# Paired gate-and-up weight transfers and a new order of layer-norm turns and routing in a one-core decoder-layer kernel

## The chip, the cores and the metric

The kernel runs on one core of a Trainium2 chip. The metric is device time in microseconds (us) of one execution. The engines are named as the profile names them: PE is TensorE's matmul side and PEld its weight loads, DVE is VectorE, ACT is ScalarE, POOL is GpSimd, SP is SyncE, which here does nothing but wait for semaphores and issue transfers.

## What is computed

One layer of a hybrid decoder on 512 tokens of width 1024, all in float32. Cut to what matters here:

```
z = x @ W_in
A = sparse attention over the top 128 keys of an indexer        # 512 wide
B = mLSTM matrix memory, causal                                 # 512 wide
x = LN(alpha*x + concat(A, B) @ W_out)                          # first layer norm
group = argmax(softmax(x @ rg_w + rg_b))                        # 4 groups of 8 experts
top 2 experts of that group per token, weights normalised
ffn = sum over chosen experts of (silu(x @ gate) * (x @ up) * weight) @ down
x = LN(alpha*x + ffn)                                           # second layer norm
out = x + sigmoid(x @ ple_gate) * (p @ ple_proj)
```

There are 32 experts. Each has a gate and an up matrix of 1024x256 and a down matrix of 256x1024, 3 MB in all, and every expert's weights are read once: 96 MB.

## The kernel before, in words

**Front part (0 to about 304 us).** Projections, attention and mLSTM, then the product with w_out, written as three fp32r products per term (lines 1874 to 1876). It is not touched.

**After w_out (lines 2153 to 2169).** TensorE runs `token_major` for tiles 2 and 3 (a tile is 128 tokens). DVE makes the layer norm of each tile and counts in `s_ln`. `turn_first(t)` (line 2144) transposes tile t in two halves of 4 blocks into two PSUM banks, ACT copies each half to SBUF (line 1086) and counts in `s_x1v`. `route(t)` (line 2135) waits for both halves of its tile and multiplies them with the router's 36 columns. The order is written out by hand: turn 0, turn 1, route 0, turn 2, route 1, route 2, turn 3, route 3. Behind it stand 25 `idle_products` (line 2164), whose result nobody reads, and then `places()` (line 2171), which counts the tokens of each expert from `chosen`, the routing that DVE makes from the logits.

**Sorting the experts.** DVE ranks the experts by load and writes `order`. The first five in `order`'s fixed list (letter F in `PLACES`, experts 0 to 4) are loaded before the routing is known. The other 27 (`LOADS`) are loaded in the order that the ranking gives: `order` holds their numbers, read by SP with `value_load` (line 608).

**Expert part.** There are 41 items; an item is up to 64 tokens of one expert (15 of the items are small, up to 32 tokens). For each item POOL gathers token rows from DRAM (`x_got`, four buffers), TensorE turns them (line 2207), multiplies with gate and up (`gate_up`, line 2210, or `gate_up_small`, line 2222), DVE and ACT make the hidden rows, TensorE turns these (lines 2265, 2241) and multiplies with down (`down`, line 2267, or `down_small`, line 2244), and POOL scatters the result to `pair_dram` (lines 835, 842). TensorE's order is gate_up(T), hidden turn (T-1), token turn (T+1), down(T-1).

**Weights in SBUF.** An expert's 6144 floats on a partition are three pieces of 2048 (`GW`; 8 KB a partition, 1 MB a piece): q 0 and 1 are gate and up together for half of the input rows each, q 2 is down. `pieces` (lines 289 to 295) gives six slots of three pieces. Pieces 0 and 1 of a slot lie side by side in SBUF and in DRAM in all six. Every piece has a semaphore of its own, `s_ew[slot][q]`. `SLOT`, `BEHIND` and `LAST` are fixed at build time: a sorted expert goes into the slot of the expert `BEHIND[n]`, once TensorE is done with that one's last item. Expert positions 1, 3 and 4 of the order (the first of `LOADS`) use slots 5, 0 and 5 again.

**SP's queue around the change (lines 602 to 629).** For each sorted expert SP waits for `s_gu >= 2*LAST+1`, loads piece 0, waits for `s_gu >= 2*LAST+2`, loads piece 1, then waits for the down product of the slot of the expert before and loads that expert's piece 2. `s_gu` grows by one at the end of each half of gate_up. Behind the last expert SP issues `pT`, `ple_proj` and two pieces of `ple_gate` (lines 623 to 627), for which nothing but slot space is needed. Then it waits until all scatters have landed and loads the pairs of expert outputs (line 674) for the second layer norm. `run` on TensorE (lines 2277 to 2306) waits for each piece with `s_ew[s][q]`. The branch for more than the expected number of tokens per expert (`general_blocks`) isn't taken with these inputs.

Of the kernel before, what the change touches and what calls it, by code (L numbers as in the profile page):

```python
# [34 lines left out]
GW = 2048  # L35
EW = 3 * GW
SLOTS = 4
# [61 lines left out]
def hybrid_layer(nc, d, out, x1_dram, pair_dram, row_dram):  # L99
    ctx = ExitStack()  # L100
    with ctx:
# [395 lines left out]
        def landed_later(first, e, s):  # L497

            return arrived(first + e, s % LATER, LATER) + 16 * USED[s % LATER]

        def arrived(T, par, ring):

            return 16 // ring * (T - par) + 16
# [14 lines left out]
        def _(sp):  # L518
# [50 lines left out]
            def load(e, s, q):  # L569
                src = d["w_exp"][bass.ds(e, 1), :, q * GW:(q + 1) * GW].rearrange("a p c -> p (a c)")  # L570
                sp.dma_start(pieces[s][q], src).then_inc(s_ew[s][q], 16)

            def first_items():
                sp.wait_ge(s_olo, 2)
                for q in range(3):
                    load(0, 0, q)
                for q in range(3):
                    if q:
                        sp.wait_ge(s_olo, 2 + q)
                    load(1, 1, q)  # L580
                sp.wait_ge(s_yt, HM)
                load(SLOTS, SLOTS, 2)

                def store(t):
                    sp.wait_ge(s_ln, 2 * t + (3 if t == NT - 1 else 2))
                    sp.dma_start(x1_dram[t * P:(t + 1) * P, :], mine[:, t, :]).then_inc(s_x1d, 16)


                store(0)
                sp.dma_start(ln_rows, d["ln2_gb"]).then_inc(s_lnw2, 16)  # L590
                sp.wait_ge(s_wo, 2)
                load(2, 2, 2)
                store(1)
                load(3, 3, 2)
                sp.wait_ge(s_wot, 2 * NT)
                load(2, 2, 0)
                store(2)
                load(2, 2, 1)
                load(3, 3, 0)
                store(3)  # L600
                load(3, 3, 1)
                load(SLOTS, SLOTS, 1)
                sp.wait_ge(s_rp, NT)
                load(SLOTS, SLOTS, 0)
                sp.wait_ge(s_rows, 3)
                before = None
                for i, n in enumerate(LOADS):
                    e = sp.value_load(order[0:1, ORDER[n]:ORDER[n] + 1], min_val=0, max_val=NE - 1)
                    for q in range(2):
                        if BEHIND[n] is not None:  # L610
                            sp.wait_ge(s_gu, 2 * LAST[BEHIND[n]] + q + 1)
                        load(e, SLOT[n], q)
                    if BEHIND[n] is None:
                        load(e, SLOT[n], 2)
                    elif BEHIND[LOADS[i - 1]] is not None:
                        sp.wait_ge(s_dn, LAST[BEHIND[LOADS[i - 1]]] + 1)
                        load(before, SLOT[LOADS[i - 1]], 2)
                    before = e
                sp.wait_ge(s_dn, LAST[BEHIND[NE - 1]] + 1)
                load(before, SLOT[NE - 1], 2)  # L620

                sp.wait_ge(s_gu, 2 * LAST[AWAY[RINGS - 1]] + 2)
                sp.dma_start(p_raw, d["pT"]).then_inc(s_pr, 16)
                sp.dma_start(proj_raw, d["ple_proj"]).then_inc(s_pr, 16)
                for q in range(2):
                    sp.wait_ge(s_gu, 2 * LAST[AWAY[SLOTS]] + q + 1)
                    sp.dma_start(gate_raw[q], d["ple_gate"][q, :, :]).then_inc(s_quarter[q], 16)
# [1241 lines left out]
        def _(pe):  # L1869
# [285 lines left out]
                token_major(3, t, 3).then_inc(s_wot, 1)  # L2155
            turn_first(0)
            turn_first(1)
            route(0)
            turn_first(2)
            route(1)  # L2160
            route(2)
            turn_first(3)
            route(3)
            def idle_products(o, m, count):

# [41 lines left out]
                    mm = t_.transpose(bank[2 + s % 2][:, c * P:(c + 1) * P], x_got[s][:, c * P:(c + 1) * P], ident[:, :])  # L2207
                mm.then_inc(s_xt, 1)

            def gate_up(T, par, full, s, q0=0, q1=2):  # L2210
                pe.wait_ge(s_xv, T + 1)
                for q in range(q0, q1):
                    pe.wait_ge(s_ew[s][q], full)
                    for c in range(4):
                        at_ = c * P + q * SEATS
                        for f in range(2):
                            mm = t_.matmul(gu_bank[par][f * SEATS:(f + 1) * SEATS, 0:2 * P], xt[par][:, at_:at_ + SEATS],  # L2217
                                           expert_rows(s, q)[:, c, f * 2 * P:(f + 1) * 2 * P],
                                           start=q == 0 and c == 0, stop=q == 1 and c == 3)
                    mm.then_inc(s_gu, 1)  # L2220

            def gate_up_small(T, par, full, s):

                pe.wait_ge(s_xv, T + 1)
                for q in range(2):
                    pe.wait_ge(s_ew[s][q], full)
                    for c in range(4):
                        at_ = (c % 2) * P + (2 * q + c // 2) * HALF
                        for j in range(4):
                            cols = expert_rows(s, q)[:, c, (j % 2) * 2 * P:(j % 2 + 1) * 2 * P]  # L2230
                            cols = cols.rearrange("p (w d) -> p w d", w=2)[:, :, (j // 2) * SEATS:(j // 2 + 1) * SEATS]
                            o = gu_bank[par][j * HALF:(j + 1) * HALF, 0:P].rearrange("p (w d) -> p w d", w=2)
                            mm = t_.matmul(o, xt[par][:, at_:at_ + HALF], cols, start=q == 0 and c == 0,  # L2233
                                           stop=q == 1 and c == 3)
                    mm.then_inc(s_gu, 1)
# [41 lines left out]
            def run(b, base, first):  # L2277
                if isinstance(b, int):
                    tables(4, FIXED)
                    idle_products(bank[3], a_lo[:, 7, :], 24)  # L2280
                    tables(TB_FIXED + 3, REST)
                    idle_products(bank[3], a_lo[:, 7, :], 4)
                    turn_tokens(0, 0)
                    small_tables()
                    for T in range(ITEMS):
                        if T == ITEMS - 6:
                            fullest = over_any(pe)
                        n = ITEM[T][0]
                        if T:
                            (gate_up_small if IS_SMALL[T] else gate_up)(T, T % 2, landed(n), SLOT[n])  # L2290
                            (turn_hidden_small if IS_SMALL[T - 1] else turn_hidden)(T - 1)
                        else:
                            gate_up(T, T % 2, landed(n), SLOT[n], 0, 1)
                            turn_tokens(T + 1, (T + 1) % 4, 2 if IS_SMALL[T + 1] else 4)
                            gate_up(T, T % 2, landed(n), SLOT[n], 1, 2)
                        if 0 < T < ITEMS - 1:
                            turn_tokens(T + 1, (T + 1) % 4, 2 if IS_SMALL[T + 1] else 4)
                        if T:
                            n = ITEM[T - 1][0]
                            (down_small if IS_SMALL[T - 1] else down)(T - 1, (T - 1) % 2, landed(n), SLOT[n])  # L2300
                        if 0 <= T - SPREAD < 4:
                            spread_norm(T - SPREAD)
                    (turn_hidden_small if IS_SMALL[-1] else turn_hidden)(ITEMS - 1)
                    (down_small if IS_SMALL[-1] else down)(ITEMS - 1, (ITEMS - 1) % 2, landed(NE - 1), SLOT[NE - 1])
                    pe.wait_ge(s_outa, ITEMS)
                    return fullest
                tables(TB_FIXED + TB_REST + TB_BLOCK * (b - 1) + 4, NE)
                turn_tokens(base, 0)

                def step(e, s, known):  # L2310
                    gate_up(base + e, s % 2, landed_later(first, e, s), s % LATER)
                    if known != 0:
                        turn_hidden(base + e - 1)
                    if known != NE - 1:
                        turn_tokens(base + e + 1, (s + 1) % 4)
                    if known != 0:
                        down(base + e - 1, 1 - s % 2, landed_later(first, e - 1, (s - 1) % SLOTS), (s - 1) % LATER)

                block_items(pe, step)
                turn_hidden(base + NE - 1)  # L2320
                down(base + NE - 1, 1, landed_later(first, NE - 1, SLOTS - 1), LATER - 1)
                wait_count(pe, s_outa, base + NE)
# [121 lines left out]
```

## Time and profile before

| | |
|---|---|
| median of 3 runs | 644.41 us (643.32 to 645.87) |
| the profiled execution itself | 646.8 us |
| its span, first to last instruction | 645.0 us |
| PE busy | 608.4 us, 94% |
| DVE, ACT, POOL busy | 355.5, 176.5, 167.9 us |
| granted TensorE clock, mean | 0.972 |
| DMA | 151.33 MB in 30013 packets |
| of these, issued by SP (queue q1) | 142.10 MB, 55.4% of 16 engines over the span |
| w_exp transfers | 96 of 1024 KB, 19 to 25 us from issue to landing in the median |

How to read it: "busy" is time in which an engine executed, waits not counted. A granted clock of 1.00 is 2.4 GHz, 0.50 is 1.2 GHz. "DMA share" is the mean busy share of the core's 16 DMA engines; it can pass 1 a little because packets overlap. The chain of waits is followed back from the last instruction; its piece "issue" is time for which the profile shows no releaser, and with a wait for several semaphores that can be a transfer.

### The profile page before, as it was taken

To read this page: it belongs to the slowest core of one execution; us is meant where nothing else is said; L and a number is where in the kernel's file an instruction comes from. 1 tells how busy PE (TensorE), PEld (TensorE's weight loads), DVE (VectorE), ACT (ScalarE), POOL (GpSimd) and SP (SyncE) were. 2 spreads that over 40 slices of the span, in tenths; PEclk is the share of its full clock that TensorE was granted. 3 is DMA by queue.
4 is the path that set the end of the run, shared out by engine and by line. 5 is a ranking of instruction groups with operands and counts; after the bars stand their busy time and mean duration, and the time that the engine had idled before them with its cause. 6 is when DMAs were issued, how large, how long until landed. Compare 5 with 4: busy or idle time off the path is not lost.

```text
span 645.0 us, 11780 instructions
## 1 busy us (share of the span) xinstructions
PE 608.4 (94%) x4601; PEld 444.9 (69%) x4601; DVE 355.5 (55%) x854; ACT 176.5 (27%) x348; POOL 167.9 (26%) x187
## 2 busy tenths in 40 slices
PE   6999999899999997999999999996799999987997
PEld 5867989687887796888875555554555565544885
DVE  6779999778979586768472122211111111129855
ACT  4565133345325234400101111110111111234321
POOL 2427373001001001341223333342323333110100
PEclk8999999999999998999699999997989999989999
DMA  6621515004001400189959999999999999968003
GB/s 219 226 67 50 196 33 196 17 34 179 2 2 39 173 2 7 60 335 422 424 199 362 376 418 416 419 416 419 415 418 416 417 416 416 423 257 362 1 2 133
DMA packets 30013, 151.33 MB, mean 235 GB/s; under 512 B 6076, under 2 KB 6540, under 8 KB 16000
## 3 DMA queue, kind: packets, MB, share of 16 engines
q1 hardware_dynamic: 24352, 142.10, 55.4%
q0 software_dynamic: 5600, 8.42, 3.6%
q8 instruction: 38, 0.62, 0.4%
q14 instruction: 23, 0.19, 0.1%
HBM read 146.67 MB, written 12.98 MB: 248 GB/s over the span
## 4 chain that ended last, share of the span: by engine, by line
PE 62%; DVE 9%; DMA 7%; issue 4%; ACT 1%; POOL 1%; SPq 0%; DVEq 0%; ACTq 0%
PE bank L2217 13%; PE bank L1874 8%; PE bank L1875 8%; PE bank L1876 8%; PE bank L2273 7%; DMA rows_x<-in_ple_gate_dram 4%; PE bank L2233 3%; DMA raw<-in_w_exp_dram 3%; PE bank L2167 2%; PE bank L2207 2%; PE bank L2250 2%; PE bank L2140 1%; PE bank L1997 1%; PE bank L1969 1%; DVE res L1351 1%
## 5 line engine op out<-in xcount | busy, mean ns | idle before, releaser
L1776 DVE COPY rows_x<-bank 128x128 f32<-128x128 f32 (+1 forms) x41 | 11.0, 267 | 177.2 <-PE bank L2265 100.1
L1874 PE MATMUL bank<-w_hi,a_hi 128*128 128x384 f32 (+1 forms) x240 | 88.4, 368 | 1.7 <-DVE a_lo L1533 1.7
L1875 PE MATMUL bank<-w_lo,a_hi 128*128 128x384 f32 (+1 forms) x240 | 86.8, 362 | 0.0
L1876 PE MATMUL bank<-w_hi,a_lo 128*128 128x384 f32 (+1 forms) x240 | 86.8, 362 | 0.0
L1874 PE MATMUL bank<-a_hi,w_hi 128*128 128x512 f32 x160 | 64.9, 405 | 3.4 <-DVE a_lo L1185 2.2
L1876 PE MATMUL bank<-a_hi,w_lo 128*128 128x512 f32 x160 | 63.2, 395 | 0.0
L1875 PE MATMUL bank<-a_lo,w_hi 128*128 128x512 f32 x160 | 62.9, 393 | 0.0
L842 POOL DMA_INDIRECT pair_dram<-rows_x,row_put x26 | 26.4, 1015 | 101.6 <-ACT rows_x L1102 101.6
L1874 PEld LDWEIGHTS bank<-w_hi,a_hi 128*128 128x128 f32 x240 | 45.6, 190 | 7.3 <-DVE a_lo L1533 2.1
L2217 PE MATMUL bank<-raw,rows_x 128*64 128x256 f32 x416 | 48.5, 385 | 1.0 <-DVE rows_x L1745 0.5
L1876 PEld LDWEIGHTS bank<-w_hi,a_lo 128*128 128x128 f32 x240 | 45.3, 189 | 4.4
L1875 PEld LDWEIGHTS bank<-w_lo,a_hi 128*128 128x128 f32 x240 | 45.4, 189 | 4.3
L1102 ACT ACTIVATE rows_x<-bank 128x512 f32<-128x512 f32 (+1 forms) x41 | 21.3, 519 | 94.5 <-PE bank L2273 72.8
L2217 PEld LDWEIGHTS bank<-raw,rows_x 128*64 128x64 f32 x416 | 30.1, 139 | 21.6 <-issue 6.4
L1097 ACT ACTIVATE pa<-bank 128x128 f32<-128x128 f32 (+1 forms) x41 | 10.7, 260 | 114.4 <-PE bank L2217 93.8
L1874 PEld LDWEIGHTS bank<-a_hi,w_hi 128*128 128x128 f32 x160 | 30.5, 191 | 12.6 <-DVE a_lo L1185 2.6
L715 POOL TENSOR_TENSOR w_lo<-raw,w_hi 128x1024 fp32r<-128x1024 f32 x12 | 30.1, 2520 | 30.7 <-ACT w_hi L900 30.7
L1876 PEld LDWEIGHTS bank<-a_hi,w_lo 128*128 128x128 f32 x160 | 30.3, 190 | 6.7
L1875 PEld LDWEIGHTS bank<-a_lo,w_hi 128*128 128x128 f32 x160 | 30.5, 191 | 5.9
L824 POOL DMA_INDIRECT y<-x_dram,row_got x26 | 26.8, 1031 | 29.0 <-DVE row_put L1695 21.4
L742 POOL TENSOR_TENSOR small<-small 128x4 f32<-128x4 f32 x4 | 4.4, 1102 | 111.0 <-DVE small L1394 111.0
L2273 PE MATMUL bank<-raw,rows_x 128*64 128x512 f32 x104 | 26.9, 641 | 5.6 <-issue 5.1
(303 smaller groups left out, 1121.8 us busy)
## 6 DMA issues: line engine op xcount, KB each, us to landing
raw<-in_w_exp_dram SPq DMA_DIRECT2D x45, 1024.0 KB, 20.2
slots<-in_w_exp_dram SPq DMA_DIRECT2D x24, 1024.0 KB, 23.2
pa<-in_w_exp_dram SPq DMA_DIRECT2D x21, 1024.0 KB, 19.1
raw<-in_w_in_dram SPq DMA_DIRECT2D x19, 512.0 KB, 4.0
raw<-in_w_wide_dram SPq DMA_DIRECT2D x4, 1536.0 KB, 7.6
raw<-in_w_out_dram SPq DMA_DIRECT2D x4, 1024.0 KB, 7.8
rows_x<-in_w_exp_dram SPq DMA_DIRECT2D x4, 1024.0 KB, 18.8
raw<-pair_dram SPq DMA_DIRECT2D x8, 512.0 KB, 8.9
```

Of the source, the lines that this page charges most:

```text
L715: g.tensor_tensor(ring(w_lo, i), raw[:, r * PW:(r + 1) * PW], ring(w_hi, i).bitcast(F32), ALU.subtract).then_inc(s_wlo, 1)
L824: g.indirect_dma_start(out=x_got[s], out_offset=None, in_=x1_halves, in_offset=bass.IndirectOffsetOnAxis(ap=row_got[:, c:c + 1], axis=0), ...
L842: g.indirect_dma_start(out=pair_halves, out_offset=bass.IndirectOffsetOnAxis(ap=row_put[:, c:c + 1], axis=0), in_=y_out[s], in_offset=None ...
L1102: a.activation(y_out[s][:, 0:width], bank[4 + s % 2][:, 0:width], ACT.Copy).then_inc(s_outa, 1)
L1874: t_.matmul(o, lh, rh, start=first, stop=False)
L1875: t_.matmul(o, lh, rl, start=False, stop=False)
L1876: return t_.matmul(o, ll, rh, start=False, stop=last)
L2167: t_.matmul(o[:, :], m[:, 0:P], m, start=True, stop=True)
L2207: mm = t_.transpose(bank[2 + s % 2][:, c * P:(c + 1) * P], x_got[s][:, c * P:(c + 1) * P], ident[:, :])
L2217: mm = t_.matmul(gu_bank[par][f * SEATS:(f + 1) * SEATS, 0:2 * P], xt[par][:, at_:at_ + SEATS], expert_rows(s, q)[:, c, f * 2 * P:(f + 1) ...
L2233: mm = t_.matmul(o, xt[par][:, at_:at_ + HALF], cols, start=q == 0 and c == 0, stop=q == 1 and c == 3)
L2273: mm = t_.matmul(bank[4 + par][half * SEATS:(half + 1) * SEATS, :], ht[:, f * SEATS:(f + 1) * SEATS], expert_rows(s, 2)[:, 2 * half + f, : ...
```

## The change

Three things in the code. First, `load_pair` takes the place of two calls of `load` for each of the 27 sorted experts: one transfer of 2 MB, 16 KB on a partition, behind the second of the two waits, which counts on the semaphore of piece 0. The down pieces, the five fixed experts and the `ple` weights are loaded as before. Second, TensorE waits once for the pair before gate_up; items of the five fixed experts still wait for each piece. Third, TensorE's order after w_out is turn 0, 1, 2, route 0, 1, turn 3, route 2, 3. The branch that isn't taken gets wait values that fit the new counts.

```
             def load_pair(e, s):
                 both = {0: raw[:, 0:2 * GW], 1: raw[:, EW:EW + 2 * GW], 2: slots[:, 0:2 * GW], 3: slots[:, EW:EW + 2 * GW],
                         SLOTS: rows_x[:, spare:spare + 2 * GW], SLOTS + 1: pa[:, 0:2 * GW]}[s]
                 src = d["w_exp"][bass.ds(e, 1), :, 0:2 * GW].rearrange("a p c -> p (a c)")
                 sp.dma_start(both, src).then_inc(s_ew[s][0], 16)
```

```diff
@@ -606,10 +616,9 @@
                     e = sp.value_load(order[0:1, ORDER[n]:ORDER[n] + 1], min_val=0, max_val=NE - 1)
-                    for q in range(2):
-                        if BEHIND[n] is not None:
-                            sp.wait_ge(s_gu, 2 * LAST[BEHIND[n]] + q + 1)
-                        load(e, SLOT[n], q)
+                    if BEHIND[n] is not None:
+                        sp.wait_ge(s_gu, 2 * LAST[BEHIND[n]] + 2)
+                    load_pair(e, SLOT[n])
                     if BEHIND[n] is None:
                         load(e, SLOT[n], 2)
@@ -2155,11 +2164,11 @@
             turn_first(0)
             turn_first(1)
+            turn_first(2)
             route(0)
-            turn_first(2)
             route(1)
+            turn_first(3)
             route(2)
-            turn_first(3)
             route(3)
@@ -2207,10 +2216,13 @@
-            def gate_up(T, par, full, s, q0=0, q1=2):
+            def gate_up(T, par, full, s, q0=0, q1=2, paired=True, up=0):
                 pe.wait_ge(s_xv, T + 1)
                 for q in range(q0, q1):
-                    pe.wait_ge(s_ew[s][q], full)
+                    if paired:
+                        pe.wait_ge(s_ew[s][0], full)
+                    else:
+                        pe.wait_ge(s_ew[s][q], up if q else full)
@@ -2222,8 +2234,8 @@
             def gate_up_small(T, par, full, s):
                 pe.wait_ge(s_xv, T + 1)
+                pe.wait_ge(s_ew[s][0], full)
                 for q in range(2):
-                    pe.wait_ge(s_ew[s][q], full)
@@ -2287,12 +2299,15 @@
                         if T:
-                            (gate_up_small if IS_SMALL[T] else gate_up)(T, T % 2, landed(n), SLOT[n])
+                            if PLACES[n] == "F":
+                                gate_up(T, T % 2, landed(n), SLOT[n], 0, 2, False, landed(n))
+                            else:
+                                (gate_up_small if IS_SMALL[T] else gate_up)(T, T % 2, landed(n), SLOT[n])
```

## Rows read from the trace of the kernel before

**Rows 1.** Windows on PE, 467 to 568 us: length, PE busy, clock, DMA share, GB/s.
```profile
467.00:568.00 101.00, 99.13 (x1105) 0.97 1.02 417
```

**Rows 2.** Chain of waits, after w_out: start us, length us, what.
```profile
304.45 1.75 PE bank L2148 x16
306.19 1.90 PE bank L2140 x16
...
309.00 3.69 PE bank L2140 x32
312.69 1.77 PE bank L2148 x8
314.48 0.61 ACT rows_x L1086
315.13 3.63 PE bank L2140 x16
318.76 7.54 PE bank L2167 x25
326.30 0.26 PE bank L2177 x10
```

**Rows 3.** Chain of waits, expert part and what follows it.
```profile
414.09 18.58 DMA raw<-in_w_exp_dram
...
438.80 4.99 issue
...
463.25 4.31 issue
...
550.03 27.71 DMA rows_x<-in_ple_gate_dram
...
581.92 1.29 DVE res L1829
```

**Rows 4.** Windows of 1 us on PE, around two changes of the clock.
```profile
312.00:313.00 1.00, 1.00 (x8) 0.58 0.95 397
...
322.00:323.00 1.00, 1.00 (x5) 0.80 1.05 442
```

**Rows 5.** Timeline, 300 to 342 us: start, length, engine, line, operation.
```profile
304.05 1.27 DVE L1527 SCALAR_TENSOR_TENSOR res<-res,small,pa 128x1024 f32<-128x1024 f32 x1
...
308.78 1.41 DVE L1549 SCALAR_TENSOR_TENSOR res<-res,small,pa 128x512 f32<-128x512 f32 x2 [0.52 <-POOL small L808]
...
324.36 0.29 DVE L1633 TENSOR_TENSOR chosen<-pa 128x128 bf16<-128x128 f32 x1
```

**Rows 6.** Timeline of SP, the first transfers of sorted experts.
```profile
334.87 1.42 SPq L571 DMA_DIRECT2D pa<-in_w_exp_dram  x3
344.56 2.05 SPq L571 DMA_DIRECT2D raw<-in_w_exp_dram  x2
349.89 1.20 SPq L571 DMA_DIRECT2D pa<-in_w_exp_dram  x2
```

**Rows 7.** A window of 1 us on all engines; last columns clock, DMA share, GB/s.
```profile
346.00:347.00 1.00, 0.83 (x7) 0.51 (x7) 0.61 (x3) 0.28 (x1) 0.00 (x0) 1.00 0.65 215
```

**Rows 8.** Windows on PE while packets of one size ran: 12 KB, 4 KB, 8 KB.
```profile
69.00:72.00 3.00, 3.00 (x20) 1.00 1.01 427
277.00:281.00 4.00, 4.00 (x20) 1.00 1.03 415
293.00:297.00 4.00, 4.00 (x19) 1.00 1.01 426
```

**Rows 9.** Timeline on POOL and SP, the last scatter, the first pair load.
```profile
571.36 0.98 POOL L835 DMA_INDIRECT pair_dram<-rows_x,row_put  x1 [0.68 <-issue]
...
578.06 0.81 SPq L674 DMA_DIRECT2D raw<-pair_dram  x2
```

**Rows 10.** DMA queues, 467 to 560 us: packets, MB, share of 16 engines.
```profile
q1 hardware_dynamic: 4962, 36.14, 93.5%
...
q8 instruction: 8, 0.13, 0.6%
```

More of the change, by code:

```diff
@@ L499, in landed_later, with landed_up @@
             return arrived(first + e, s % LATER, LATER) + 16 * USED[s % LATER]
+        def landed_up(full, s):
+            return full - 16 * (USED[s % LATER] - 1)
         def arrived(T, par, ring):
@@ L2289, in run @@
                         if T:
-                            (gate_up_small if IS_SMALL[T] else gate_up)(T, T % 2, landed(n), SLOT[n])
+                            if PLACES[n] == "F":
+                                gate_up(T, T % 2, landed(n), SLOT[n], 0, 2, False, landed(n))
+                            else:
+                                (gate_up_small if IS_SMALL[T] else gate_up)(T, T % 2, landed(n), SLOT[n])
                             (turn_hidden_small if IS_SMALL[T - 1] else turn_hidden)(T - 1)
                         else:
-                            gate_up(T, T % 2, landed(n), SLOT[n], 0, 1)
+                            gate_up(T, T % 2, landed(n), SLOT[n], 0, 1, False, landed(n))
                             turn_tokens(T + 1, (T + 1) % 4, 2 if IS_SMALL[T + 1] else 4)
-                            gate_up(T, T % 2, landed(n), SLOT[n], 1, 2)
+                            gate_up(T, T % 2, landed(n), SLOT[n], 1, 2, False, landed(n))
                         if 0 < T < ITEMS - 1:
@@ L2310, in step @@
                 def step(e, s, known):
-                    gate_up(base + e, s % 2, landed_later(first, e, s), s % LATER)
+                    full = landed_later(first, e, s)
+                    gate_up(base + e, s % 2, full, s % LATER, 0, 2, False, landed_up(full, s))
                     if known != 0:
```

## The prediction

> **What bounds the kernel now.** Read the stretches apart. From 338 us on TensorE works through 41 items while the DMA engines bring 81 MB of sorted weights behind them. A window over the last 101 us of it shows both full [rows 1]: PE busy for 99.13 us, DMA share 1.02 at 417 GB/s. So the chain of waits has to say which ends last. In [rows 3] it sits on a weight transfer until 414.09 + 18.58 = 432.67 us, then twice on "issue" pieces of 4.99 and 4.31 us in front of a down product, which end at 443.79 and 467.56. A pause without a named releaser, in front of a product that waits for weights, on an engine that does nothing else, I read as a landing that came late. After 467.56 PE runs almost without a pause for a hundred us: its end hangs on the landing at 467.5, and not on later ones. The last row but one is the transfer stream itself, whose last piece (ple_gate) lands at 577.74. So two ends race. Path A: landing at 467.5, then PE's fixed work, then the last scatter, issued at 571.36 and landed when SP can issue the pair load at 578.06 [rows 9]. Path B: the stream, 577.74, then two passes over the gate weights. They meet in the layer norm at 581.92 [rows 3]. Both hang on when the stream of sorted experts starts, on holes in it, and on its rate. That start hangs on the routing, [rows 2]: after w_out one chain through PE, turns and routes, 25 idle products, then the counting at 326.30.
>
> **Part 1: the order of turns and routes.** No work is added or removed: 4 turns and 4 routes. Before, route 3 had to wait for ACT's copy of tile 3's second half, 314.48 to 315.13: 0.65 us [rows 2]. In the new order route 2 stands between turn 3 and route 3. It takes half of the 3.69 us of x32, 1.85 us, at full clock and twice that at half, and covers the copy of 0.61 us. The new waits: turn 2 comes at 304.45 + 1.75 = 306.2, and its layer norm ended at 304.05 + 1.27 = 305.32; turn 3 comes after three turns (2.65 us) and two routes (3.75 us), at 310.85, and its layer norm ended at 308.78 + 1.41 = 310.19 [rows 5]. Neither waits, the second by 0.66 us only. Saved: 0.65 us, if the clock does as before. The price of that "if": the granted clock fell to half at about 312.2 and rose again at about 322.4 [rows 4]. The last route took 3.63 us for 16 products, the first 1.90 [rows 2], the 25 idle products 7.54. Before the fall PE had run mostly route products of 36 columns with turns between. With the fall at the same moment the same sum of work is left behind it, and only the 0.65 us goes. The idle products end at 326.30, `chosen` at 324.36 + 0.29 = 324.65, so PE is the later one and gives the whole 0.65 us on to the counting, the sorting, SP's first sorted transfer at 334.87 [rows 6] and the first items. What hides it: nothing; the DMA engines stood idle just then, so the stream starts earlier by as much.
>
> **Part 2: one wait instead of two.** Piece 0 now waits for the second half of gate_up too. Queued behind that wait is all of SP's list. Where 20 us of transfers are in flight (the table has 19 to 25 us from issue to landing; the last row of the chain 27.71 [rows 3]), it costs nothing; that backlog is the cover. At the start there is none. SP issued three pieces (3.1 MB, 7.4 us at 425 GB/s) at 334.87, the next at 344.56 and the one after at 344.56 + 2.05 - 0.33 = 346.28 [rows 6]; I take 0.33 us for an issue. The share had already dipped to 0.65 in 346:347 [rows 7]: data of the transfer issued at 344.56 came just when the three had ended. With the pair the issue moves to 346.28: a hole of 1.72 us in the stream. Bounds: 1.2 (the end of the three may lie behind by a little, so that some is covered; a gain is excluded, since nothing is issued earlier) and 1.9 (a longer set-up of a 2 MB transfer); I take 1.7, the difference of the two issues, since the dip shows no reserve. The next pair moves from 349.89 to 349.89 + 1.20 - 0.33 = 350.76, behind 2 MB that then runs until about 353: covered. Later waits are covered more deeply still. Issuing costs SP 27 x 0.33 us less, all in waits.
>
> TensorE in turn waits for a whole pair. Where it was starved, at 432.67, it would begin with the first half only then, 1.75 us later; the pause of 4.99 us that follows absorbs this, since its end is a landing [rows 3]. The second such place lies before the pause of 4.31 us. After 467.56 PE is full [rows 1], so the landings are ahead of it, and nothing is added.
>
> **Part 3: packets of 16 KB.** No packet of weights of that size runs before. Rows of one size [rows 8]: 4 KB 415 GB/s, 8 KB 426 (424 over longer stretches), 12 KB 427. A packet on one of 16 engines so takes 4096 x 16 / 415 = 158 ns and 8192 x 16 / 425 = 308 ns. If time is a constant plus a slope, the constant is 2 x 158 - 308 = 8 ns; a packet of 16 KB is 608 ns instead of 616, and a pair (8 of them on an engine) gains 8 x 8 = 64 ns. The 12 KB row supports a gain this small and no larger. By 467.5 the pairs of 15 experts have landed: -1.0 us; by the end 27: -1.7 us. Bounds: 0 (the packets are cut at 8 KB again) and, if the rate rose to 435 GB/s for two thirds of the bytes, -1.9 us by 467.5.
>
> **The sum**, against the profiled execution (646.8 us, span 645.0; 2.4 us above the median). Path A: -0.65 + 1.7 - 1.0 = +0.05 us. Path B: -0.65 + 1.7 - 1.7 = -0.65 us. The later decides, A: no change, 644.41 + 0.05 = 644.5 us. A run of this kernel can tell about 0.5%, 3.2 us, from no change.
>
> **The rivals.**
>
> (a) **The clock keeps up, or falls later: faster.** With three turns in a row the work before the fall is denser at first, and turn 3 comes 1.9 us earlier between the routes. If it doesn't fall, route 3 ends at 310.85 + 0.90 + 3.75 = 315.5, the 25 products take 25 x 0.235 = 5.9 us more and end at 321.4, and `chosen` (5.9 us behind route 3) at the same time. That is 4.9 us less than 326.30, in place of 0.65: 640.2 us. A fall only after route 3 gives about 4: 641. For it: a clock that stood at 1.00 through turn and route in turn from 304 to 312, and the spread of 2.5 us between three runs of the same kernel, about such a step. Against: routes 2 and 3 still stand together, as long as the stretch before which it fell. Chance 0.27.
>
> (b) **The clock falls earlier: slower.** Routes 0 and 1 now also stand together, from 307.1. Each us of full-clock work that slips behind the fall costs one us. A fall at 309.5 instead of 312.2 leaves 6.0 us of work behind it, which end at 321.5; with the idle products at half clock for some us, they end near 329: +2.7 against before, with the hole 647.5 to 648 us. It decides if the fall comes before about 311.5. Chance 0.12.
>
> (c) **No gain of the packets,** since a transfer of 16 KB a partition is cut at 8 KB: A is +1.05, 645.5 us. For it: 426 against 427 GB/s. Chance 0.13.
>
> (d) **Packets of 16 KB are slow.** The only ones of that size are instruction fetches: 0.6% of 16 x 93 us for 8 packets is 1.1 us each, where an 8 KB packet of q1 takes about 0.31 [rows 10]. Weights at that pace would take 0.5 us more a packet, 27 x 8 x 0.5 = 108 us: 750 us. Against: those fetches come alone, from another queue, and 12 KB packets kept 427 GB/s. Chance 0.02.
>
> (e) **Each transfer has a fixed cost in the queue,** which 27 fewer save. The rows leave little for it: 1 MB transfers moved 426 GB/s and 1.5 MB ones 427 [rows 8], 2.461 against 2.456 us a MB, a third of a transfer apart: 0.02 us a transfer, 0.5 us in all, 644.0 us. Chance 0.02. The Trainium skill (DMA: Bandwidth & Descriptors, Anatomy of one DMA) gives a DMA about 2 us of fixed cost plus its bytes over 436 GB/s, by which 27 fewer would give 54 us if it were paid one after another; the trace disagrees for a full queue, as 2.46 us a MB has no room for it.
>
> **How the numbers follow.** My forecast has 0.44. The forecast, (c) and (e) lie within 0.5%, (a) mostly beyond it on the fast side, (b) about half on the slow side, and some of (a) and (b) stay within. Faster 0.25, same 0.65, slower 0.10. The range goes from 640.0, where (a) ends, to 648.0, where (b) ends. Without the clock's cases it is 643.5 to 645.7: the hole's 1.2 to 1.9 and the rate's 0 to -1.9.
>
> **What would show each step.** Part 1: route 3 starts right behind route 2, no ACT copy between; SP's first sorted transfer at 334.2; a clock that falls at another time shows rival (a) or (b) at once, in when the idle products end. Part 2: the first pair behind a wait is issued at about 346.3 less the shift, and the DMA share is well below 1 for some 2 us there. Part 3: windows without gathers at 428 to 430 GB/s, packets fewer by 27 x 128 = 3456, to about 26560. Path A: the late landing before the last pause moves by no more than 0.5 us. I am wrong if the pause of 4.31 us is gone (then PE, not the stream, is the bound), if the gathers come late behind larger packets so that token turns wait, or if the hole is filled.

## The result, and the profile after

| | changed kernel | kernel before |
|---|---|---|
| median of 18 runs each, same chip | 640.25 us (636.47 to 648.13) | 644.32 us (639.64 to 645.87) |
| ratio | 0.9948, 95% interval 0.9925 to 0.9970 | |
| profiled execution, span | 639.69 us, 637.9 us | 646.8 us, 645.0 us |

The change made the kernel faster by 4 us in the median, 0.5% by the ratio. I had forecast no change; the time moved by 4 us, and still lies in the range I gave. The ratio leaves out the four slowest runs of the changed kernel (646.28 us and more) as disturbed; they matter here, because they look like a part of the answer. The changed kernel's 18 runs form two groups: 11 at 636.5 to 641.0 us with a mean granted clock of 0.982 to 0.990, and 7 at 644.2 to 648.1 with 0.969 to 0.976. Nothing lies between. The mean of all 18 is 641.93 against 643.93, only 2.0 us less, and by the spread of the two sets that is known to about 2 us (my estimate).

One warning for what follows: the profiled execution of the kernel before (646.8 us) is slower than each of its 113 timed runs beside the kernels of this document (highest 646.48). The 7.1 us between the two spans are more than the change is worth.

The page of the changed kernel:

```profile
PE 601.8 (94%) x4601; PEld 442.2 (69%) x4601; DVE 355.1 (56%) x854; ACT 176.4 (28%) x348; POOL 167.4 (26%) x187
...
DMA packets 26124, 151.32 MB, mean 237 GB/s; under 512 B 5644, under 2 KB 6108, under 8 KB 15568
```

PE was busy 6.6 us less than before with the same 4601 matmuls: the same work at a higher clock. Packets fell from 30013 to 26124. Of these 3889, 3456 are the ones I counted (27 x 128); 432 more are packets under 512 B, 6076 before, 16 for each of the 27 transfers saved, which I had left out. So no packet of a pair was cut at 8 KB, and rival (c) is out.

The chain of waits after w_out, to be laid beside [rows 2] (L2157 is a turn, L2149 a route, L2176 the idle products, L2186 the start of the counting):

```profile
302.32 2.62 PE bank L2157 x24
304.94 3.50 PE bank L2149 x32
308.44 0.90 PE bank L2157 x8
309.34 3.50 PE bank L2149 x32
312.83 7.38 PE bank L2176 x25
320.22 0.26 PE bank L2186 x10
```

Routes 2 and 3 follow each other in one piece of 3.50 us; the 0.61 us of ACT and the 3.63 us of a route at half clock are gone. From the first turn to the counting it was 326.30 - 304.45 = 21.85 us before and is 320.22 - 302.32 = 17.90 now: 3.95 us. The clock says why (windows on PE; clock, DMA share and GB/s are the last three columns):

```profile
312.00:313.00 1.00, 1.00 (x10) 1.00 1.04 426
313.00:314.00 1.00, 1.00 (x5) 0.69 0.95 401
316.00:317.00 1.00, 1.00 (x4) 0.61 0.99 414
```

The granted clock still falls, but at about 313.4, when all four routes are done, and is back at full before 317. In [rows 4] it was at half from 312.2 to 322.4, over a turn, a route and nearly all idle products.

SP's first transfers of sorted experts (compare [rows 6]), and windows on all engines around the second of them:

```profile
328.77 0.36 SPq L581 DMA_DIRECT2D pa<-in_w_exp_dram  x1
...
340.21 0.33 SPq L581 DMA_DIRECT2D raw<-in_w_exp_dram  x1
```

```profile
339.00:340.00 1.00, 1.00 (x11) 0.47 (x7) 0.00 (x0) 0.00 (x0) 0.00 (x0) 1.00 0.47 161
340.00:341.00 1.00, 0.83 (x7) 0.46 (x7) 0.68 (x3) 0.28 (x1) 0.00 (x0) 1.00 0.03 10
...
460.00:550.00 90.00, 87.38 (x967) 51.23 (x957) 16.48 (x48) 13.85 (x34) 32.67 (x32) 1.00 1.01 419
291.00:295.00 4.00, 4.00 (x19) 3.30 (x19) 2.93 (x5) 0.00 (x0) 1.53 (x1) 1.00 1.02 430
```

The hole is there: 11.44 us between the two issues against 9.69 before, 1.75 us more, with a DMA share of 0.47 and then 0.03.

The chain in the expert part (compare [rows 3]), a wait of PE for expert weights late in it (timeline), then the last scatter on POOL and the pair load on SP (compare [rows 9]):

```profile
505.10 28.18 DMA slots<-in_w_exp_dram
...
539.86 30.84 DMA rows_x<-in_ple_gate_dram
570.72 1.92 ACT w_hi L1119
```

```profile
533.41 2.81 PE L2229 MATMUL bank<-slots,rows_x 128*64 128x256 f32 x24 [1.08 <-DMA slots<-in_w_exp_dram]
```

```profile
564.97 0.98 POOL L844 DMA_INDIRECT pair_dram<-rows_x,row_put  x1 [0.68 <-issue]
```

```profile
571.00 0.81 SPq L683 DMA_DIRECT2D raw<-pair_dram  x2
```

PE now waits for expert weights as late as 533 (and 0.56 us more before a down product at 543.86), where before it did so last at 467.56. The last piece of the stream lands at 539.86 + 30.84 = 570.70 and the pair load follows 0.3 us behind it, as it did before (577.74 and 578.06). That alone doesn't say which of the two waits for the other; the last three experiments do.

**Where the 7.1 us between the two spans went,** cut at the same four events in each (first turn, first sorted transfer, pair load, end):

| | before | after | difference |
|---|---|---|---|
| start to first turn | 304.45 | 302.32 | -2.1 |
| to first sorted transfer | 30.42 | 26.45 | -4.0 |
| to pair load | 243.19 | 242.23 | -1.0 |
| to the end of the span | 66.9 | 66.9 | 0 |

The first row is code that the change doesn't touch; the first turn starts at 302.1 to 307.4 us in the profiled executions of the kernels below. Without it there are 5.0 us, four of them in the stretch where the clock changed.

### The profile page after: what moved, and what is told of

Read it like the earlier page. It is cut to its first block, busy times and chain, and to the rows that moved or that the text cites. A ratio compares the mean times of both kernels' runs of the same rounds, so it can differ in the third digit from the quotient of the medians.

```text
span 637.9 us, 11699 instructions
## 1 busy us (share of the span) xinstructions
PE 601.8 (94%) x4601; PEld 442.2 (69%) x4601; DVE 355.1 (56%) x854; ACT 176.4 (28%) x348; POOL 167.4 (26%) x187
## 4 chain that ended last, share of the span: by engine, by line
PE 57%; DMA 14%; DVE 9%; issue 2%; ACT 1%; POOL 1%; DVEq 0%; ACTq 0%; SPq 0%
PE bank L2229 12%; DMA slots<-in_w_exp_dram 9%; PE bank L1883 8%; PE bank L1885 8%; PE bank L1884 8%; PE bank L2285 6%; DMA rows_x<-in_ple_gate_dram 5%; PE bank L2176 2%; PE bank L2245 2%; PE bank L2216 2%; PE bank L2006 1%; PE bank L1978 1%; DVE res L1360 1%; PE bank L1993 1%; PE bank L2149 1%
## 5 line engine op out<-in xcount | busy, mean ns | idle before, releaser
L2229 PE MATMUL bank<-slots,rows_x 128*64 128x256 f32 x224 | 28.1, 408 | 5.3 <-DMA slots<-in_w_exp_dram 5.3
```

## The experiments

Theory: the order of turns and routes sets when the clock falls, and that is the gain. First rival: the pairs gain it. Second rival: the two groups of runs are chance. In the result lines "before" is the kernel before, run beside it on the same chip, and a ratio is against it. Different sets of kernels ran on different chips; the mean of the kernel before was 643.41, 643.28 and 643.29 us beside the three sets below, so they can be compared with each other.

**Each part alone.** The order of turns and routes alone:

```diff
             turn_first(0)
             turn_first(1)
+            turn_first(2)
             route(0)
-            turn_first(2)
             route(1)
+            turn_first(3)
             route(2)
-            turn_first(3)
             route(3)
```

> The kernel before with the new order of turns and routes alone, transfers as before. Theory 1 (the order changes how often and how long the clock is halved behind w_out, and the transfers are about neutral): the runs fall into two groups as with the whole change, one near 637 to 641 us with a mean granted clock of 0.98 or more, one near 644 to 648 us with 0.97, and the median is 2 to 4 us below the kernel before. Rival (the paired transfers carry the gain): within 1 us of the kernel before, one group.

Measured: 639.99 us median of 12 (before 643.75), ratio 0.9973 (0.9942 to 1.0003). The same two groups: 8 runs at 638.7 to 641.7, 4 at 644.8 to 647.5. By the median this is nearly the whole gain; by ratio and interval alone it isn't separated from no change, because the upper group is in it. In its profile (a run of the lower group) the granted clock falls at 314.1, 11.1 us behind the first turn and behind all four routes, as in the changed kernel (313.4, 11.1 us).

The pairs alone, in the old order:

> The whole change without the new order: turns and routes as before, the pair of gate and up in one transfer. Theory 1: hole of 1.7 us at the start against packets of 16 KB, net within 1 us of the kernel before (643.5 to 645.3 us), the granted clock as there. Rival: 2 to 4 us faster than before.

Measured: 641.79 us (641.08 to 645.43), ratio 0.9990 (0.9969 to 1.0011). The medians are 2.0 us apart, the means 0.7: no gain that can be told from none. Its runs lie in two groups too, 8 at 641.1 to 642.5 and 4 at 644.2 to 645.4. Its chain of waits:

```profile
307.08 1.75 PE bank L2157 x16
...
316.77 1.98 PE bank L2149 x16
318.74 7.37 PE bank L2176 x25
```

The last route took 1.98 us, full clock, in the same order in which [rows 2] have it at 3.63. The fall came later in this execution, at 319.6: the old order doesn't always lose the clock where [rows 4] show it. Even so the profiled execution took 645.01 us and belongs to the upper four, because its first turn came only at 307.08, 4.8 us later than in the changed kernel's profile. A time in the upper group needn't come from the clock behind w_out.

The wait alone: the kernel before, with both 1 MB pieces behind the second wait.

```diff
-                            sp.wait_ge(s_gu, 2 * LAST[BEHIND[n]] + q + 1)
+                            sp.wait_ge(s_gu, 2 * LAST[BEHIND[n]] + 2)
```

> The kernel before, but SP waits for the second half of gate_up ahead of both pieces, which stay two transfers of 1 MB. It prices the hole without the larger packets. Theory 1: the stream starts 1.7 us later and nothing pays it back, so 0.9 to 1.7 us slower than the pair alone and 1 to 1.7 us slower than the kernel before. Rival (the hole is filled by other traffic): within 0.5 us of the kernel before.

Measured: 644.88 us, ratio 1.0012 (0.9991 to 1.0034): +1.1 us in the medians, not resolved.

**Holding the clock.** The changed kernel with turns and routes taking turns, and four of the 25 idle products moved ahead of the last route:

```diff
             turn_first(0)
             turn_first(1)
-            turn_first(2)
             route(0)
+            turn_first(2)
             route(1)
             turn_first(3)
             route(2)
+            idle_products(bank[0], a_lo[:, 7, :], 4)
             route(3)
...
-            idle_products(bank[3], a_lo[:, 7, :], 25)
+            idle_products(bank[3], a_lo[:, 7, :], 21)
```

> The whole change, but turn 3 goes between route 1 and route 2, turn 2 between route 0 and route 1, and 4 of the 25 idle products stand between route 2 and route 3, so that no two routes stand together without dense work between. Theory 1: the clock is not halved there in any run, the upper group is gone, all runs at 638 to 641.5 us, first sorted transfer about 26.5 us behind the first turn. If the clock falls all the same, the two groups stay and the thought that route products let it fall is wrong.

Measured: 639.14 us median of 6 (637.15 to 641.89), ratio 0.9928 (0.9902 to 0.9953).

The same without the four idle products, so nothing but turn 2 and route 0 swapped against the changed kernel:

> The whole change, but with turn 2 between route 0 and route 1 and turn 3 between route 1 and route 2, all 25 idle products behind. Routes 2 and 3 stand together, with 25 dense products right behind. Theory 1: the clock can be halved there for some 3 us only and late, so the group near 645 us is gone, and runs lie at 637.5 to 642 us. Rival (what counts is the number of turns ahead of the routes): groups as with the change itself.

Measured: 640.11 us median of 8 (637.66 to 641.25), mean 639.64, ratio 0.9936 (0.9913 to 0.9960). The windows over 20 us behind w_out, of this kernel and then of the changed one:

```profile
305.00:325.00 20.00, 19.82 (x148) 1.00 1.01 424
```

```profile
305.00:325.00 20.00, 19.85 (x143) 0.91 1.02 427
```

The clock stays at 1.00 throughout, and so it does in each window of 1 us from 300 to 336 in the profiles of all eight kernels in which turns and routes take turns. Its chain of waits shows what is late next:

```profile
312.42 3.51 PE bank L2149 x32
...
321.53 0.29 DVE chosen L1642
```

```profile
321.88 0.19 PE L2186 MATMUL bank<-chosen,tri 128*128 128x32 bf16 x1 [0.18 <-DVE chosen L1642]
```

DVE's routing (`chosen`) now sets when the counting can begin, but only just: PE has ended the idle products 0.18 us before (second view, timeline of PE). From the first turn (305.25) to the counting it takes 16.6 us.

**Losing it on purpose.** Turns 0, 1, 2, routes 0, 1, 2, then turn 3 and route 3:

```diff
             turn_first(2)
             route(0)
             route(1)
-            turn_first(3)
             route(2)
+            turn_first(3)
             route(3)
```

> The changed kernel with the four routes less spread than before or after: turns 0, 1 and 2, then routes 0, 1 and 2, then turn 3 and route 3, the same products in all. Theory (a long stretch of narrow products is what loses the clock, and the changed kernel's two levels of time come from whether it is lost behind w_out): a longer stretch of routes without a turn between them halves the clock early in every run, and all runs lie where the slower ones of the change lie, 644 to 648 us, median 646. Rival (the order of routes and turns has nothing to do with it, the clock falls by chance): the same spread as the change, median 640 to 641.

Measured: 645.11 us median of 12 (641.86 to 649.59), ratio 1.0028 (0.9997 to 1.0058). Its window and its chain:

```profile
305.00:325.00 20.00, 19.31 (x109) 0.66 1.02 425
```

```profile
305.24 2.62 PE bank L2157 x24
307.86 6.93 PE bank L2149 x48
314.79 1.77 PE bank L2157 x8
...
316.58 0.61 ACT rows_x L1095
...
317.23 3.63 PE bank L2149 x16
320.86 7.71 PE bank L2176 x25
328.57 0.26 PE bank L2186 x10
```

The clock fell at 311.2, within the three routes, and rose again at 324.9. Three routes took 6.93 us where three at full clock take 5.3 (3.50 x 1.5); turn, route and idle products behind them took the durations of half clock in [rows 2]. From first turn to counting: 328.57 - 305.24 = 23.33 us, 5.4 more than with the change. The same products in another order cost 5.2 us in the median against the control on the same chip (639.94, below, which differs also in how one pair is loaded). I had expected an early fall in every run, and that failed: there are again two groups, 5 runs at 641.9 to 642.7 and 7 at 645.0 to 649.6. The order moves the whole set of runs; it doesn't fix each.

**The pairs at a clock that stays up.** Three kernels with the order of the first of these two (four idle products ahead of route 3). The transfers of before, each piece behind its own wait:

> The kernel before with the interleaved order and 4 of the 25 idle products between route 2 and route 3, transfers as before. It holds the clock fixed behind w_out, so that what is left between this and the three runs beside it is the transfers alone. Theory 1: clock at 1.00 there in every run, median 639 to 640.5 us, within 0.5 us of the paired kernel with the same order. Rival (the pair saves something of its own): 1 us or more slower than the paired kernel.

Measured: 640.7 us (638.02 to 642.07), mean 640.37, ratio 0.9958 (0.9938 to 0.9978). So the order alone, held, is worth 0.4% of the kernel before. The same, with both pieces behind the second wait:

> As the unpaired kernel with the interleaved order, but both 1 MB pieces wait for the second half of gate_up. It prices the hole at a fixed clock. Theory 1: the fourth transfer of sorted experts is issued 1.7 us later, the late landings of the expert part too, and the time is 1 to 1.7 us above the unpaired kernel. Rival (the hole doesn't reach the end): no difference over 0.5 us.

Measured: 642.1 us (639.84 to 643.37), mean 641.83, ratio 0.9977 (0.9959 to 0.9995): the hole costs 1.4 to 1.5 us in medians and means alike, known to about 1 us by the spread of the two sets (my estimate). From the first sorted transfer to the pair load it took 243.41 us where the unpaired kernel took 241.22. Its issues (timeline of SP; in the window 340:341 the DMA share was 0.03):

```profile
328.68 1.42 SPq L571 DMA_DIRECT2D pa<-in_w_exp_dram  x3
340.12 0.85 SPq L571 DMA_DIRECT2D raw<-in_w_exp_dram  x2
```

And pairs, but the first one behind a wait in two pieces, which fills the hole:

```diff
-                    if BEHIND[n] is not None:
-                        sp.wait_ge(s_gu, 2 * LAST[BEHIND[n]] + 2)
-                    load_pair(e, SLOT[n])
+                    if n == LOADS[1]:
+                        for q in range(2):
+                            sp.wait_ge(s_gu, 2 * LAST[BEHIND[n]] + q + 1)
+                            load(e, SLOT[n], q)
+                    else:
+                        if BEHIND[n] is not None:
+                            sp.wait_ge(s_gu, 2 * LAST[BEHIND[n]] + 2)
+                        load_pair(e, SLOT[n])
```

> The paired kernel with the interleaved order, but the one pair behind which the stream ran dry (sorted expert at position 3) is loaded as two pieces with two waits again; the other 26 stay paired. Theory 1: the hole of 1.7 us is gone, the gain of the larger packets stays, so 1 to 1.7 us faster than the paired kernel with the same order, 637 to 639 us. Rival (the end hangs on TensorE, not on the stream): no difference over 0.5 us.

Measured: 639.13 us (636.90 to 642.36), mean 639.33, ratio 0.9929 (0.9906 to 0.9952): the same as with the hole (639.14, mean 639.13, 0.9928). The issue is back at 9.68 us behind the first:

```profile
331.54 0.36 SPq L581 DMA_DIRECT2D pa<-in_w_exp_dram  x1
...
341.22 2.05 SPq L575 DMA_DIRECT2D raw<-in_w_exp_dram  x2
```

With 1 MB pieces the late wait cost 1.4 us; with pairs, filling the hole gained nothing. The traces say why. Windows on PE, in this order: this kernel, over the first 30 us of its sorted stream and at the next place where the queue waits for a whole pair; the paired kernel with the hole, the same 30 us; the changed kernel, at the same place; the unpaired kernel, the same 30 us:

```profile
331.54:361.54 30.00, 29.36 (x322) 1.00 0.93 341
358.54:359.54 1.00, 1.00 (x9) 1.00 0.39 112
```

```profile
331.66:361.66 30.00, 29.36 (x322) 1.00 0.90 339
```

```profile
355.77:356.77 1.00, 1.00 (x9) 1.00 0.66 221
```

```profile
329.28:359.28 30.00, 29.36 (x322) 1.00 0.96 353
```

The pair of the fourth sorted expert too waits for a second half of gate_up. It is issued 27.2 us behind the first, with or without the split, where the unpaired kernel has issued that expert's first piece after 25.5, and the stream runs short there a second time. Filling the first hole only deepens the second: after 30 us both paired kernels had moved 10.2 MB, the unpaired one 10.6, and 0.4 MB are 1 us of the stream.

The packets' own gain is 1.0 us (means) to 1.9 us (ratios) in the kernels with the hole filled (639.33 against 640.37, 0.9929 against 0.9958), and 2.7 us in those with the hole (639.13 against 641.83; 2.2 against the 639.64 of the kernel above without the four moved products). The first isn't clear of noise by itself, at about 1.3 us either way (my estimate). The rates agree with it: over the 200 us behind those 30 the two paired kernels moved 419 GB/s, the two unpaired ones 417 and 416. For the 85 MB of sorted weights that is 1.0 to 1.5 us, an estimate from these rates.

**Which path ends last.** I had said that the last scatter and the pair load hang on PE's fixed work. Three kernels on one chip. The control, with turns and routes taking turns and the first pair split:

> Routes and turns alternating (t0 t1 r0 t2 r1 t3 r2 r3), pieces paired but for the first transfer that waits, which comes in two pieces. It is the control of the next two. Theory (order alone keeps the clock, the split gains nothing): 639 to 640 us, ratio 0.992 to 0.994, no run above 643. Rival (the split fills 1.4 us of the hole and the stream's end sets the time): 638 us, ratio 0.991.

Measured: 639.94 us (636.61 to 643.06), ratio 0.9945 (0.9922 to 0.9968). The rival, that the split fills the hole and gives 638 us, is out for a second time. With half of the last gate piece of the stream (q = 1; the expectations call it the first, but the diffs of this kernel and the next change the second):

```diff
-                    sp.dma_start(gate_raw[q], d["ple_gate"][q, :, :]).then_inc(s_quarter[q], 16)
+                    c = GW // 2 if q else GW
+                    sp.dma_start(gate_raw[q][:, 0:c], d["ple_gate"][q, :, 0:c]).then_inc(s_quarter[q], 16)
```

> The control with the first ple_gate piece half as long, 512 KB instead of 1 MB (it leaves out that half of the gate weights' values). Theory (the stream's end releases the last scatter and the pair load): the pair load is issued 1.2 us sooner behind the first sorted transfer, 239.9 us where 241.2 was usual, and the time is 1.2 us under the control's. Rival (TensorE's fixed work and the last scatter set it, as I predicted): the pair load stays at 241 us and the time within 0.3 us of the control's.

Measured: 638.71 us (636.16 to 639.63), ratio 0.9929 (0.9905 to 0.9953), 1.2 us under the control in the median and 1.6 in the mean, known to about 1.2 us (my estimate). And with that piece issued behind the first pair load, its rounding on ACT and its splitting on DVE moved to match, and the next piece's rounding one step later:

```diff
-                for q in range(2):
-                    sp.wait_ge(s_gu, 2 * LAST[AWAY[SLOTS]] + q + 1)
-                    sp.dma_start(gate_raw[q], d["ple_gate"][q, :, :]).then_inc(s_quarter[q], 16)
+                sp.wait_ge(s_gu, 2 * LAST[AWAY[SLOTS]] + 1)
+                sp.dma_start(gate_raw[0], d["ple_gate"][0, :, :]).then_inc(s_quarter[0], 16)
...
-                if t == 0:
-                    sp.dma_start(gate_raw[2], d["ple_gate"][2, :, :]).then_inc(s_quarter[2], 16)
+                if t < 2:
+                    sp.dma_start(gate_raw[1 + t], d["ple_gate"][1 + t, :, :]).then_inc(s_quarter[1 + t], 16)
```

> The control with the first ple_gate piece issued behind the first pair load rather than ahead of it, and its rounding moved to after the fourth ple_out tile. Theory (the stream's end holds the last scatter and pair load): the pair load is issued some 2.5 us sooner behind the first sorted transfer, and of that 0.5 to 1.5 us are left at the end, since the gate weights' rounding now comes later. Rival (TensorE's fixed work sets the pair load): it is issued at 241 us as before, and the time is the same or up to 2 us longer, because the gate weights come late.

Measured: 641.89 us (638.97 to 644.66), ratio 0.9977 (0.9953 to 1.0002), 2.0 us over the control. The last scatter (timeline of POOL) and first pair load (timeline of SP) of the three, in this order:

```profile
566.87 0.98 POOL L849 DMA_INDIRECT pair_dram<-rows_x,row_put  x1 [0.68 <-issue]
...
574.28 0.81 SPq L688 DMA_DIRECT2D raw<-pair_dram  x2
```

```profile
561.94 0.98 POOL L850 DMA_INDIRECT pair_dram<-rows_x,row_put  x1 [0.68 <-issue]
...
567.21 0.81 SPq L689 DMA_DIRECT2D raw<-pair_dram  x2
```

```profile
562.05 0.98 POOL L848 DMA_INDIRECT pair_dram<-rows_x,row_put  x1 [0.68 <-issue]
...
566.45 0.81 SPq L687 DMA_DIRECT2D raw<-pair_dram  x2
```

Counted from each kernel's first sorted transfer (332.76, 327.53, 327.96):

| | last scatter issued | last piece of the stream landed | pair load issued | scatter to pair load |
|---|---|---|---|---|
| control | 234.1 | 241.2 | 241.5 | 7.4 |
| half a gate piece | 234.4 | 237.8 | 239.7 | 5.3 |
| gate piece behind | 234.1 | 238.2 | 238.5 | 4.4 |

PE's expert products end at the same time in all three (232.9 to 233.2); what moves is how long the last scatter needs, and it goes with how much the DMA engines still had to move from its issue until they fell idle, by the windows of 1 us: 1.4, 0.75 and 0.63 MB. In none of the three is the stream over when the scatter is issued. The third has the least left, and there too the DMA share was 0.61 just behind the issue, and the last piece landed (ACT's rounding of it starts) 4.1 us behind it (window on PE, then timeline of ACT):

```profile
562.00:563.00 1.00, 0.00 (x0) 1.00 0.61 255
```

```profile
566.16 1.91 ACT L1123 ACTIVATE w_hi<-rows_x 128x2048 fp32r<-128x2048 f32 x1 [4.89 <-DMA rows_x<-in_ple_gate_dram]
```

So the scatter's landing hangs on the stream's end. The 0.5 MB taken out there (1.25 us at 419 GB/s) came back as 1.8 us of pair load and 1.2 us of time. How long a scatter takes with nothing beside it, no run here shows. The chain of the third kernel shows both the scatter as the releaser and the price of moving the piece:

```profile
562.05 4.26 DMA pair_dram<-rows_x,row_put
...
569.11 10.64 DMA y<-in_ple_gate_dram
...
579.77 1.92 ACT w_hi L1123
```

The pair load came 3 us sooner, as the theory has it, but the gate pieces, now in one queue with the pair loads, came later, and the chain went over to them. My 0.5 to 1.5 us of gain was wrong; moving a transfer off the end of one queue only put it into the next bottleneck.

## Why the prediction was wrong

**The step that failed** is in Part 1: "With the fall at the same moment the same sum of work is left behind it, and only the 0.65 us goes." It took the moment of the fall for fixed while the work before it was being reordered. The fall came after the last route instead, 4.0 us were gained up to the first sorted transfer, and rival (a), at 0.27, is what the profiled run shows and the likely history of the 11 faster ones. Its mechanism was right: it had route 3 end 11.05 us after the first turn, and it ended after 312.83 - 302.32 = 10.51; for a fall only after route 3 it had about 4 us, and 3.95 were gained up to the counting. That its 640.2 us meets the measured 640.25 is luck: 640.2 was for a clock that doesn't fall at all (for this case it had 641), and the measured median stands over two groups. The bare 0.65 us of ACT's copy is a part of the 4.0.

**Rival (b)** is the likely reading of the other 7 runs: 647.5 to 648 us with a fall that comes earlier, against 644.2 to 648.1 measured. I have no profile of such a run, so this is argued. A late first turn can put a run up there as well: it came at 302.1 to 307.4 us in the profiles, and the control, with its clock held, took 643.06 us with a first turn at 307.37. But that comes ahead of the change in every kernel, and it doesn't explain why only some orders have the upper group. What is shown: in the order of the change 11 of 30 runs (18 and the 12 of the order alone) were at 644.2 us or more. With turns and routes taking turns, the same products gave 38 runs (four kernels with pairs, two of them with four idle products moved forward) none of which was above 643.1 us, and 24 runs with single pieces none above 643.4. Chance, the second rival of the experiments, is out. With three routes in a row the median went to 645.1. I treated (a) and (b) as exclusive; they were two outcomes of one kernel, and the median follows the more frequent one.

**Nor was the fall of before fixed.** [Rows 4] show one execution, with the fall 7.7 us behind the first turn; in the same order it came after 8.3 us in the kernel with the late wait alone and after 12.5 in the one with the pairs alone. The evidence was in front of me: three runs 2.5 us apart, which I noted and weighed too little.

**Part 1's small steps held.** Turn 3 didn't wait in the changed kernel, and route 3 started right behind route 2. In (a) I had the idle products and `chosen` end together, 17.0 us behind the first turn; with the clock held they did so within 0.2 us, and the counting came after 16.6. With four idle products moved ahead of route 3 it is `chosen` that is late, by 1.1 us.

**Part 2** held for the first hole: 1.75 us against 1.7 predicted, and with 1 MB pieces 1.4 to 1.5 us of time at a held clock (1.1 in the medians of the old order). Its "Later waits are covered more deeply still" was wrong for pairs: at the fourth sorted expert's pair the DMA share dips to 0.66 in the changed kernel, and to 0.39 once the first hole is filled. No run isolates what TensorE's longer wait for a whole pair cost.

**Part 3** had -1.0 to -1.7 us; the runs give 1.0 to 1.9 with the hole filled and up to 2.7 with it, and the rates 1.0 to 1.5. The term had the right sign and about the right size; its constant of 8 ns a packet, from which it came, isn't shown. Over 460 to 550 us the stream moved 419 GB/s, against 417 in [rows 1]; with gathers and scatters in it the 428 to 430 I named weren't reached. The window at 291 us shows how much a short one varies: it moves 8 KB packets in both kernels, at 430 GB/s now and 426 in [rows 8], 1% apart, and my 8 ns of 616 are about as much. Rival (d), 750 us, is out. Rival (e), 0.02 us a transfer, is too small to be told from Part 3 by these runs. By the 2 us of fixed cost a DMA that the Trainium skill (DMA: Bandwidth & Descriptors, Anatomy of one DMA) gives, 27 transfers fewer would be an estimated 54 us; the section fits it to transfers that GpSimd issues, and these are issued by SP. No kernel here gained as much as 5 us in the median.

**"The later decides, A"** was wrong. The experiments on the gate piece show that the stream decides, through the landing of the last scatter, which I had counted as part of path A with PE's end in front. In the changed kernel PE waits for expert weights until 533, and my "after 467.56 PE is full" didn't carry over to a kernel that starts 4 us sooner. By path B the forecast would have been 643.8 us: closer by 0.7, and still without the clock.

**The version that beats both kernels** is the changed one with turns and routes taking turns: mean 639.64 against 641.93 for the change (3.6 and 2.0 us under the kernel before beside each), highest run 641.25 against 648.13, by the ratios 0.9936 and 0.9948. In the median there is nothing between them (640.11, 640.25): the gain is that the upper group is gone.

## What to carry to other kernels

Where the profile shows the granted clock changing inside the stretch that you reorder, the moment of the change is an outcome of the order and not a given: price the kernel for each place where it can fall, and spread narrow products between wide ones. Look at all runs before a median is explained: two groups can mean two histories, and an order that removes the slower one can be worth more than a transfer made larger. When a hole in a stream is filled, look at the next place where the queue waits: here it ran dry there instead. And before a path is said to end with an engine's work, look at whether its last write lands beside a full stream: what is late may then be the stream.

## What was not expected of the hardware

- The same 4 turns, 4 routes and 25 idle products took 16.6, 17.9, 21.9 or 23.3 us from first turn to counting, by their order and the clock; of that, waiting for ACT's copy is 0.7 us at most. In the changed kernel the granted clock was at 0.69 in a window in which PE was busy for 1.00 of 1.00 us, and stayed at full in others with the same busy time.
- The last scatter took 4.3, 5.3 and 7.4 us to land, with less or more of the weight stream left beside it. A full stream doesn't end at once either: in the control the DMA share went 0.77, 0.63, 0.54, 0.40, 0.05 in the five windows of 1 us from 568.
- The first hole in the stream cost 1.4 us with 8 KB packets. With pairs, filling it gained nothing, because the same 0.4 MB were missing some 15 us later, at the next wait for a whole pair.
